# GLA products in place in two buffer sets, the keys' products moved from GpSimd to VectorE, first unit prepared early, zero state left out

## The diff under test

- `E` and `QK` become `EQ[0]` and `EQ[1]`, of the same total size: even units use one, odd units the other, and the products are written over the exponentials. `diff(u)` now waits for the last `at` job of unit u-2 (for unit 1, or 5 in layer 1, for the last value pair).
- The keys' products go from POOL to DVE, each just ahead of the asks' product of its level. `p_gla_prod` and `p_own_prod` are gone.
- Layer 0: `diff(0)`, `E(0)`, `ke(0)`, the decays and the products of unit 0 go into `v_gla_in` and `a_gla_in`, `diff(1)` ahead of the loop. The running sums of the decays stand elsewhere among the value pairs. ACT makes `E(u+1)` at the head of its unit, `qe` behind `ke`.
- Layer 0: for units 0 and 1, whose state is zero, `S` isn't cleared, `O` leaves the state's products out, `qe` isn't made, and the first state is copied, not added.
- Layer 1: `diff` of the next unit ahead of the state work, `E` ahead of the turned keys, PE's r projections ahead of the state's products.

```diff
@@ a_gla_in
-                    if l and j == 3 and i >= 2:
-                        a_own_E(4, range(4) if i == 2 else range(4, LEVELS))
+                    if j == 3 and i >= 2:
+                        levels = range(4) if i == 2 else range(4, LEVELS)
+                        if l:
+                            a_own_E(4, levels)
+                        else:
+                            a_gla_E(0, 0, *list(units(0))[0], levels=levels)
@@ v_gla_in
-            if l == 0:
-                v_gate2(l, 0)
             ve.wait_ge(*step_of("loaded_rowsl%d" % l))
             for j in range(4):
                 pair_sums(g, i + 1 + j)
+                if l == 0 and j in (0, 2):
+                    v_gate2(l, j // 2)
+                if l == 0 and j == 2:
+                    v_gla_diff(0, 0, *list(units(0))[0])
                 if l == 0:
                     v_columns(0, (1, 2, 2, 2)[j])
...
-                if j < 2 and (l or j):
+                if l and j < 2:
                     v_gate2(l, j)
...
+                if l == 0 and j == 3:
+                    v_gla_keys(0, 0, *list(units(0))[0])
+                    v_gla_prod(0, 0, *list(units(0))[0])
@@ t_gla_O
+                carried = (ph, i) != ("c", 0)
...
-                        ins = pe.matmul(o[:, x * P:(x + 1) * P], S[:, d, hd, et * P:(et + 1) * P], qes[u % 2][:, hd, :],
-                                           start=False, stop=True)
+                        if carried:
+                            ins = pe.matmul(o[:, x * P:(x + 1) * P], S[:, d, hd, et * P:(et + 1) * P], qes[u % 2][:, hd, :],
+                                               start=False, stop=True)
@@ t_gla_1
+            t_r(1, TX, 1)
             t_state(1)
-            t_r(1, TX, 1)
             t_r(1, TX, 2)
@@ v_own_prod (v_gla_prod alike)
-                ve.tensor_tensor(halves(QK[:, :, lev, :], lev, 1 - d), halves(qT[:, :, tok], lev, 1 - d), halves(E[:, :, lev, :], lev, 1 - d),
-                                 ALU.mult).then_inc(vector_steps, V.step(("QK", 1, y, lev)))
+                keys, asks = (halves(EQ[y % 2][:, :, lev, :], lev, half) for half in (d, 1 - d))
+                ve.tensor_tensor(keys, halves(kT[:, :, tok], lev, d), keys, ALU.mult).then_inc(vector_steps, V.step())
+                ve.tensor_tensor(asks, halves(qT[:, :, tok], lev, 1 - d), asks, ALU.mult).then_inc(vector_steps, V.step(("QK", 1, y, lev)))
@@ v_gla_1
             v_own_keys(4)
             v_own_prod(4)
+            v_own_diff(5)
             v_ctx_state(0)
             v_ctx_keys(1)
             ve.memset(own_att[2], 0.0).then_inc(vector_steps, V.step())
             v_own_queries(4)
-            v_own_diff(5)
+            v_own_att(4)
             v_ctx_state(1)
-            v_own_att(4)
...
@@ v_gla_S
+                    if (ph, i) == ("c", 0):
+                        ve.tensor_copy(S[:, d, 2 * w:2 * w + 2, :], bank(("S", l, u, w)).rearrange("p (a b) -> p a b", b=GDV)).then_inc(
+                            vector_steps, V.step(("free", ("S", l, u, w))))
+                        continue
@@ v_gla
-            ve.memset(S.rearrange("p a b c -> p (a b c)"), 0.0).then_inc(vector_steps, V.step(("S", l, 0, "c", 0)))
+            v_gla_diff(l, 1, *us[1])
...
-            v_gla_diff(l, 0, *us[0])
-            v_gla_keys(l, 0, *us[0])
-            v_gla_qe(l, 0, *us[0])
-            v_gla_prod(l, 0, *us[0])
```

More of the change, by code:

```diff
@@ L425, in build @@
         e_top = top[0]
-        E = alloc(GH, LEVELS, P)
-        QK = alloc(GH, LEVELS, P)
+        EQ = [alloc(GH, LEVELS, P) for _ in range(2)]
         bwd_gl = [alloc(GH, TX)]
@@ L2036, in a_gla_in @@
                         gate_steps[i]()
-                    if l and j == 3 and i >= 2:
-                        a_own_E(4, range(4) if i == 2 else range(4, LEVELS))
+                    if j == 3 and i >= 2:
[4 more added lines that the diff above has]
+                            a_gla_E(0, 0, *list(units(0))[0], levels=levels)
                 act.wait_ge(tensor_jobs, at(("job", (key, "b"))))
                 act.copy(vt[:, 0:2, (2 * j + 1) * P:(2 * j + 2) * P], token_pairs(bank((key, "b"))[:, 0:TX])).then_inc(scalar_steps, A.step(("free", (key, "b"))))
-                if l and j == 2:
-                    a_own_D(4)
-                    a_ctx_D(0)
+                if j == 2:
+                    if l:
+                        a_own_D(4)
+                        a_ctx_D(0)
+                    else:
+                        a_gla_ke(0, 0, *list(units(0))[0])
+                        for d in range(2):
+                            a_tile_decay(0, d)
         def v_gla_in(l, n):
@@ L2665, in a_gla_ke, with a_gla_E @@
                 a_to_end(l, d, tt, ke, ("Ek", l, u))
-        def a_gla_E(l, u, ph, i, d, tt):
+        def a_gla_E(l, u, ph, i, d, tt, levels=range(LEVELS)):
             if needs(l, ph, i)[0]:
-                for lev in range(LEVELS):
+                for lev in levels:
                     act.wait_ge(vector_steps, at(("diff", l, u, lev)))
                     for half in range(2):
-                        e_ = halves(E[:, :, lev, :], lev, half)
+                        e_ = halves(EQ[u % 2][:, :, lev, :], lev, half)
                         act.activation(e_, e_, ACT.Exp, scale=(-1.0 if half != d else 1.0) / 16).then_inc(scalar_steps, A.step(("E", l, u, lev)))
@@ L2703, in v_gla_diff @@
                 ve.wait_ge(vector_steps, V.n)
-                if u > 0 and needs(l, *list(units(l))[u - 1][0:2])[0]:
-                    ve.wait_ge(pool_steps, at(("Kp", l, u - 1, LEVELS - 1)))
+                if u == 1:
+                    ve.wait_ge(tensor_jobs, at(("job", (("vp", l, 3), "b"))))
+                if u > 1:
+                    ve.wait_ge(tensor_jobs, at(("job", ("at", l, u - 2, 2))))
                 for lev in range(LEVELS):
@@ L2727, in v_gla_prod @@
                     ve.wait_ge(scalar_steps, at(("E", l, u, lev)))
[L2728 to L2741, removed]
+                    keys, asks = (halves(EQ[u % 2][:, :, lev, :], lev, half) for half in (d, 1 - d))
+                    ve.tensor_tensor(keys, halves(kT[:, :, tok], lev, d), keys, ALU.mult).then_inc(vector_steps, V.step())
+                    ve.tensor_tensor(asks, halves(qT[:, :, tok], lev, 1 - d), asks, ALU.mult).then_inc(vector_steps, V.step(("QK", l, u, lev)))
         def v_gla_qe(l, u, ph, i, d, tt):
@@ L4605, in _ @@
                     p_columns(0)
-                    for u, unit_ in enumerate(units(l)):
-                        p_gla_prod(l, u, *unit_)
-                else:
-                    for y in range(4, 8):
-                        p_own_prod(y)
                 p_pads(l)
```

89 lines of the change are left out of this document (34 added, 55 removed).

## The computation

```python
def step(state, inp):                       # one chunk of one direction, per head
    cum = jnp.cumsum(gc, axis=-2)           # log decay of the keys' 128 channels
    o_inter = einsum('bhcd,bhde->bhce', qf * exp(cum), state)
    decay = exp(where(mask, cum_i - cum_j, -inf))
    att = einsum('bhid,bhjd,bhijd->bhij', qf, kf, decay)
    o = o_inter + einsum('bhij,bhje->bhie', att, vf)
    state = exp(last)[..., None] * state + einsum('bhcd,bhce->bhde', kf * exp(last - cum), vf)
    return state, o
# 4 heads, key width 128, value width 256; forwards and backwards, first over the
# context (from a zero state), then over the tokens (from the context's end state)
```

## Baseline

| | us |
|---|---|
| median of 3 runs (lowest, highest) | 2656.95 (2656.38, 2664.14) |
| the profiled execution, its own time | 2660.27 |
| its span, first to last instruction | 2658.5 |
| PE busy | 2581.7 |
| DVE busy | 1959.1 |
| POOL busy | 114.2 |
| GLA of layer 0, first `at` to the end of the last `O` | 684.2 to about 829 |
| GLA of layer 1, first `kt` to the end of the last `O` | 1967.3 to 2049.0 |

### Profiler output for the unedited kernel

The page is one execution under the profiler, slowest core; times in us unless marked ns, Lnnn a source line. Parts: engine busy times, 40 slices in busy tenths (PEclk is TensorE's granted clock), DMA queues, the critical chain, the costliest instruction groups (busy, mean ns, idle before and its releaser), DMA issues. The chain is left out here.

```text
span 2658.5 us, 43227 instructions
## 1 busy us (share of the span) xinstructions
PE 2581.7 (97%) x16812; PEld 2184.8 (82%) x16812; DVE 1959.1 (74%) x3941; ACT 844.6 (32%) x1915; POOL 114.2 (4%) x164
## 2 busy tenths in 40 slices
PE   9999899999999999999999999999999999999998
PEld 8777699979666887568887888888788986798997
DVE  7882599656897478888857776688487568768996
ACT  2133233133553112662233333301454223133431
POOL 0000000010331000000000000010021000000000
PEclk9999999999999999999999999999999999999999
DMA  5353844453211222102223222264221441243443
GB/s 208 126 187 113 298 160 162 175 208 119 104 33 40 82 93 72 56 32 80 80 80 111 80 96 80 96 222 143 96 88 49 151 135 56 96 154 132 168 166 127
DMA packets 87497, 315.75 MB, mean 119 GB/s; under 512 B 9552, under 2 KB 11600, under 8 KB 87296
## 3 DMA queue, kind: packets, MB, share of 16 engines
q1 hardware_dynamic: 78736, 281.18, 29.7%
q0 software_dynamic: 8560, 31.81, 3.4%
HBM read 311.91 MB, written 1.05 MB: 118 GB/s over the span
## 5 line engine op out<-in xcount | busy, mean ns | idle before, releaser
L646 PE MATMUL ps<-sb 128*128 128x128 f32 (+1 forms) x8344 | 1356.3, 325 | 8.3 <-ACT sb L818 3.6
L646 PEld LDWEIGHTS ps<-sb 128*128 128x128 f32 x8344 | 1246.2, 191 | 121.3 <-issue 10.2
L959 PE MATMUL ps<-sb 128*128 128x256 f32 (+1 forms) x2320 | 616.2, 423 | 11.5 <-DVE sb L1038 3.5
L959 PEld LDWEIGHTS ps<-sb 128*128 128x128 f32 x2320 | 438.9, 191 | 170.6 <-issue 94.5
L3721 DVE SCALAR_TENSOR_TENSOR sb<-sb 128x512 f32<-128x512 f32 (+1 forms) x480 | 275.5, 616 | 8.7
L818 ACT COPY sb<-ps 128x256 f32<-128x256 f32 (+1 forms) x221 | 76.1, 345 | 396.6 <-PE ps L646 334.7
L659 DVE TENSOR_TENSOR sb<-sb 128x512 f32<-128x512 f32 x160 | 110.0, 687 | 90.4 <-PE ps L646 57.2
L722 ACT COPY sb<-ps 128x128 f32<-128x128 f32 (+1 forms) x252 | 75.3, 299 | 217.6 <-PE ps L646 213.9
L661 DVE TENSOR_TENSOR sb<-sb 128x512 f32<-128x512 f32 x160 | 110.7, 692 | 5.5
L4375 DVE SCALAR_TENSOR_TENSOR sb<-sb 128x512 f32<-128x512 f32 (+1 forms) x176 | 101.0, 615 | 14.8 <-ACT sb L4321 9.8
L662 DVE TENSOR_TENSOR sb<-sb 128x512 f32<-128x512 f32 x160 | 109.6, 685 | 0.0
(11 more groups left out here) (534 smaller groups left out, 2811.1 us busy)
## 6 DMA issues: line engine op xcount, KB each, us to landing
sb<-in_w SPq DMA_DIRECT2D x530, 512.0 KB, 3.7
sb<-in_wa POOLq DMA_DIRECT2D x44, 512.0 KB, 5.3
sb<-in_crow POOLq DMA_DIRECT2D x5, 512.0 KB, 5.9
sb<-in_two POOLq DMA_DIRECT2D x2, 832.0 KB, 6.6
sb<-in_x SPq DMA_DIRECT2D x2, 512.0 KB, 4.9
sb<-in_ctx POOLq DMA_DIRECT2D x1, 1024.0 KB, 9.0
sb<-in_v_bias POOLq DMA_DIRECT2D x2, 512.0 KB, 3.8
sb<-in_par SPq DMA_DIRECT2D x1, 764.0 KB, 6.7
```

The lines of the kernel that those rows point to most:

```text
L646: ins = pe.matmul(o, w, xs(i), start=(fresh and i == 0), stop=(i == len(ws) - 1), skip_group_check=True)
L959: ins = pe.matmul(o[:, i * n:(i + 1) * n], w, rhs(k), start=(k == 0), stop=(k == kt - 1))
```

## A guess before measuring

PE was taken as busy 97% of the span, with DVE setting the period in layer 0's GLA. Layer 0's +4.8 and layer 1's +2.7 gave +7.5 us, 2664.5 from 2656.95; likeliest 2660 to 2669.

## Measured

Change in run time: +0.25%.

The changed kernel takes 2665.23 us (median of 20 runs, 2661.06 to 2670.58) against 2657.84 for the kernel before (20 runs, 2653.18 to 2669.81); the ratio is **1.0025, interval 1.0017 to 1.0033**, 4.5 to 8.8 us slower (the two medians alone lie 7.4 us apart, 1.0028). The forecast was 2664.5 from 2656.95, a ratio of 1.0028.

A forecast was written before the change was run, and what follows sets the result against it.

The forecast's parts named there:

- The value pairs: Layer 0: diff(0) ahead of the third pair's parts delays P6, +4.4 us, and low clock after it adds 1.7 us.
- the 3.3 us of DMA wait move along and hide nothing: Layer 0's adaLN products: their weight waits come later with the stall and absorb none of it.
- The unit: Layer 0's GLA: fourteen products on DVE take 4.83 us, period 19.25, in all +1.9 us.
- The two sets give nothing here: Layer 0's units: no gain, as DVE never waited for POOL's last product and has no idle time to fill.
- The zero state: Layer 0, units 0 and 1: leaving out the zero state's products and qe, and copying the first state, gives -3.2 us.
- Layer 0's sum: Layer 0: +1.9 unit, -3.2 zero state, +4.4 stall and +1.7 clock, together +4.8 us.
- Layer 1: Layer 1's GLA: a 5.1 us wait for ke(1), then DVE packed to unit 7's products; +2.7 us, +1.5 if the clock holds.
- The sum: Whole kernel: +4.8 in layer 0 and +2.7 in layer 1, +7.5 us, giving 2664.5 us on the median.
- the stall came: Against the rival that the value pairs' stall doesn't come, 2658 us; chance 0.15 together with no effect at all.
- layer 1 lost no more than costed: Against the rival that layer 1 loses +9 us by waits and low clock, 2671 us; chance 0.17.
- DVE needs 0.34 a product and not 0.21: Against the rival that DVE gets faster than PE's 17.4 us per unit, -10, 2647 us; chance 0.10.
- the likeliest case: Whole kernel: the costed course, 2660 to 2669 us, chance 0.58, lying across the 0.3% line at 2664.9; same 0.50, slower 0.40.

The follow-up runs named there:

- e1: The changed kernel with one line moved: diff(0) behind the third value pair's sums instead of ahead of its parts; ratio to the kernel before 1.0014.
- e7: The changed kernel with diff(0) issued twice at its new place, the second writing the same values again; ratio to the kernel before 1.0049.
- e12: The changed kernel with diff(0) behind the third value pair's sums and layer 1's GLA order as before; ratio to the kernel before 1.0000.
- e4: The kernel before with only the zero state's work for units 0 and 1 left out; ratio to the kernel before 0.9985.
- f1: The kernel before without the zero state's work, ACT reading layer 0's outputs of units 0, 1, 4, 5 and first states; ratio 0.9948.
- f2: The changed kernel with diff(0) later, ACT reading outputs of units 0, 1, 4, 5 and first states, and layer 1 reordered; ratio to the kernel before 0.9960.
- f3: f1 with layer 1's first states copied by ACT too; ratio to the kernel before 0.9950, median 2641.95 us.
- e3: The changed kernel with the keys' products back on POOL, in place in the two buffer sets; ratio to the kernel before 1.0044.
- e2: The changed kernel with layer 1's GLA instruction order as before, keys' products still on DVE; ratio to the kernel before 1.0024.

## Afterwards

### Why the prediction was right, point by point

- **The value pairs, +4.4 and +1.7.** Right in mechanism and size: P6 waited 5.04 (forecast 5.0), clock 1.63. Removed by one moved line (e1), grown by 4.41 with a second dose (e7). The start of at(0) moved by 4.8 us on average (69.7 to 74.6), not 6.1. The DMA wait was 3.3 and 3.8 before and 2.1, 2.3 and 2.7 in the three profiles of the changed layer 0, which makes up the difference. But that the stall hid a part of it isn't shown: e1, e12, e4, f1, f2 and f3, which have no stall, have only 2.4 to 3.1 too. Over all kernels, at(0) lies at 74.4 with the 5.0 us wait (four profiles) and at 68.9 with 0.6 (eight), 5.5 apart. So whether "the 3.3 us of DMA wait move along and hide nothing" was wrong stays open.
- **The unit, +1.9.** 14 products 4.81, period 19.20. From output 2 to output 6: 75.9, 75.9 and 76.2 against 74.5: +1.5 (forecast +1.9; unit 2's output was bound by PE and not, as forecast, by DVE). "The two sets give nothing here" held for the unit: its period is DVE's sum. e3 shows what the early `E`, which the sets allow, does with POOL at work: the period grows to 20.86.
- **The zero state, -3.2.** e4 alone: ratio 0.9985 (4.0 us), -3.6 to -3.9 at O(7). From at(0) to output 2 the changed kernel took 47.0, 46.7 and 47.0 against 50.8 and 50.6, -3.8. Of these, 1.8 lie between outputs 0 and 1 (17.03 to 15.24, forecast 1.8), 1.0 to 1.4 between 1 and 2 (19.24 to 18.2 and 17.9, forecast 1.4), and 0.7 to 1.0 ahead of output 0, where the clock was low before. So the sign and size hold, with 2.8 to 3.2 for the zero state itself.
- **Layer 0's sum, +4.8,** was too large: O(7) moved from 211.3 to 213.0 (means of two and three profiles), +1.7. Of the 3.1 between, 1.3 arise ahead of at(0) (the shorter DMA wait), 0.6 from there to output 2, 0.4 are the periods, and about 0.9 that the clock was low behind output 6 in both profiles of before and in one of three after. I had looked for clock losses that the change adds, not for those that it ends or that come and go between executions.
- **Layer 1, +2.7.** Two and two profiles of the kernels themselves give 68.7 and 70.9, +2.2; with the other kernels of the same order and products 68.3 and 71.0. The wait for `ke(1)` was 4.6 (forecast 5.1), that ahead of unit 5's level 0 was gone, `state(2)` waited 0.95 (1.6). DVE did stand packed as walked, from 1987.71 to 2032.0, 44.3 us (forecast 44.6). But the step that gave the loss to DVE's sum was wrong: PE didn't wait for DVE's products of unit 7, and the stretches of e2 and e12 put 1.6 to 2.1 of the loss on the new order, though their ratios don't settle it. In place of level waits in unit 7 the chain ran over a bank: r projection 6 waited 2.45 for DVE's read of unit 4's state (L2597), which now stands behind the masked copies of unit 6. Two stretches of 3.4 us at 0.50 lay in this stage before the change as well. After it PE worked 4.2 and 3.4 us at that clock, which costs 0.4 us more than before, where 1.7 was forecast.
- **The sum, +7.5.** Measured +6.6 (4.5 to 8.8). The stages in the profiles give 1.7 + 2.2 to 2.7, 4 to 4.5 us. That is just below the lower end of the interval, and the stages' own spread is 2 us; no run here places the 2 us between. So the sum's closeness is in part luck: layer 0 was costed 3 us too high against the profiles, and a loss that no profile places made up for most of it.
- **The rivals.** None took over: the stall came, layer 1 lost no more than costed, DVE needs 0.34 a product and not 0.21. The kernel lay below the 0.3% line, as the likeliest case did.

### What to carry to other kernels

Preparing the first item of a loop early is free only if every engine has slack at the place it is moved to; look at which engine is already waited for there (0.62 us were enough of a sign), and put the new work behind what the others wait for. When an engine is packed, moving work onto it costs its length less what the contender had cost: here 0 to 0.5 us a unit in layer 0, and 2.4 in layer 1, where DVE's products had run undisturbed. The gain lies in handing the packed engine's reads to one that idles, which here also let it run ahead of the outputs. Judge an edit of a few microseconds by ratios of many runs, for here a single profile's stages moved by 2 to 3 us with the same code, in part by the clock.

### What was not expected of the hardware

- Which of DVE's operations POOL's meet matters more than that they overlap. Beside seven subtractions of DVE (two inputs in SBUF) POOL's products follow each other every 1.13 us (e3, 745.47 to 747.73), and the subtractions take 6.44 in place of 4.30. Beside masked copies out of PSUM (one input in SBUF) POOL's follow each other every 0.69 us (kernel before, 788.47 to 791.21), and the copies take 4.83, against 4.80 in the changed kernel without POOL.
- The same wait doesn't always cost clock: after 2.60 us ahead of unit 6's output PE ran at 0.50 in both profiles of the kernel before; after 3.35 us at the same place it ran at 1.00 in two of three profiles of the changed code, and at 0.50 in the third and in e1, e7 and e12.
- Nor does it always cost the same clock: behind the 5.04 us wait PE worked 3.4 us at a granted clock of 0.50 (1.2 GHz) in one profile of the changed kernel and 4.3 in the other, where the clock had fallen 2.5 us before the wait ended. Behind e7's 9.45 us it was 5.8.
